# A decoder trunk on eight cores: tokens also loaded turned, the first retention key ahead of the queries

## The chip, the cores and the metric

One Trainium2 chip, all 8 cores. Each core computes 64 of the 512 output tokens, with no exchange between cores: every core reads all the weights and the tokens up to its own from HBM. The metric is the device time of the slowest core in microseconds (us), as the median of repeated executions. A profile is of one execution and shows the slowest core unless another is named.

## What is computed

The reference adds a mixer and an expert layer to the residual stream, between RMS norms:

```python
a = rmsnorm(h, norm1_w)                         # 528 tokens: 16 learned ones, then 512
proj = a @ w_in                                 # keys, queries, values, output gates, input and forget gates
h_m = mlstm_heads(mq, mk, mv, i_pre, f_pre)     # 4 heads, stabilised by running maxima
ret = retention_heads(rotary(rq), rotary(rk), rv)   # 4 heads, fixed decays
y = concat(head_norm(sigmoid(mo) * h_m), silu(rg) * head_norm(ret))
h = h + y @ w_out
t = rmsnorm(h, norm2_w)
# 8 heads: scores of 2 x 128 keys, best 16 sums, 16 experts for each head and token
h = h + sum(softmax(top) * gelu(u_e . t) * v_e)
out = rmsnorm(h, final_norm_w)
```

A chunkwise recurrence in the reference is one causal sum over all earlier tokens, and that is how the kernel computes it.

## The kernel before

Each core holds 544 token rows (padding, learned tokens, then its own 64 last), in one tile of 32 rows and four of 128, numbered 0 to 4. `NORM_OF` is the order in which they are treated: tile 4, which has the core's own tokens, first, then 0 to 3. Products of activations and of keys are made of fp32 values split into a high part (fp32r) and a low rest: `three` (L993) issues three matmuls for each product, high by high, high by low, low by high.

There is no scheduler. Each engine has its own list of instructions, written by hand, which it works through in that order; semaphores tie the lists together, and an instruction that waits holds up all that is behind it on its engine. SyncE (SP) issues the loads. Weight blocks of 128 x 1024 (512 KB) go through a ring of 8 places, `raw`; `load_block` (L356) waits until the block 8 uses earlier has been read.

The stages, with their lines:

1. *Norm and turn.* The norm's gain is spread over the partitions by two matmuls (L1037). For each token tile: ScalarE sums the squares and makes the reciprocal root (`token_rstd`, L491 to 498), VectorE multiplies the rows by root and gain (`norm_rows`, L713), TensorE turns the tile by 8 transposes (`turn_rows`, L1020), ScalarE rounds it to the high part and VectorE makes the rest (`high_xt`, `low_xt`). Between the tiles stand the core's own 64 columns times the 8 query blocks (`own_columns_times`, L1012 to L1017), each as its block lands.
2. *Gates, first key, memory queries.* 32 matmuls make the rows of the input and forget gates (L1058). The queries are turned (L1079). `retention_keys(0)` is 48 matmuls (L996, in `three`). Then the own queries times the turned memory key weights (L1090), and `retention_keys(1)` in two halves with the transposes L1102 between them. ScalarE's `split_high` (L508) makes a key block's high part once it has landed, GpSimd's `split_low` (L430) the rest. Between them VectorE works through the gate rows, 4 partitions x 544: bias, log of the sigmoid, running sum, running maximum (L753 to 771).
3. *Scores.* `memory_scores(0)` and `(1)`, 48 matmuls each, `spread_gates` (L1116), `retention_scores(0)` (L1131), then `retention_keys(2)` and `(3)`. VectorE's `turn_keys` (L780) rotates each key.
4. *Probabilities.* `turn_probs` (10 transposes, L1149), the output gates (`own_columns_times` of 8 blocks), `retention_scores(1)`; then `weighted_tokens` (L1167), probabilities times token rows, which begins at L1175, and values, output weights, expert queries.
5. *Experts.* VectorE picks the experts (`route`). GpSimd issues 64 gathers of 128 rows x 8 KB (L463), through 9 places; for each, VectorE makes a dot product (L955), ScalarE a gelu and a diagonal, TensorE the weighted sum (L1332).

Of the kernel before, what the change touches and what calls it, by code (L numbers as in the profile page):

```python
# [58 lines left out]
BIG = slice(1, KT)  # L59
S_BANK = [4, 6]  # L60
U_BANK = [0, 2]
OWN_AT = 288
R_BANK = [4, 0]
TURN_BANK = 6
TURN_SMALL = 4
KHALF = TOK // 2
# [32 lines left out]
PX_BANKS = [[2, 3, 0, 1], [5, 7, 6, 4]]  # L99
O_BANK = 5  # L100
V_BANK = [2, 1]
Y_BANK = 3
# [5 lines left out]
PQ_SLOT = [14, 10]  # L108
# [11 lines left out]

def ring_use(b):

    if b < B_V:
        return b
    if B_WO <= b < B_PQ:
        return b - NH
    return None

RINGED = [b for b in range(B_END) if ring_use(b) is not None]  # L130

def mixer_peer_kernel(nc, x_keys, x_own_in, w_blocks, w_gates, gate_bias, head_gain_in, gain1_in, gain2_in, final_gain,
                      keys_in, consts_in, gate_consts, rope_in, ret_in, w_experts, out):
    ctx = ExitStack()
    with ctx:
# [19 lines left out]
        one_row = sb("one_row", [1, P])  # L156
# [13 lines left out]
        with ExitStack() as mixer_rows:  # L170
            xn_h = sb("xn_h", [P, KT, D], F32R, mixer_rows)
            xn_l = sb("xn_l", [P, KT, D], F32R, mixer_rows)
            with ExitStack() as region:
                xf = sb("xf", [P, KT, D], scope=region)
                gain_row = sb("gain_row", [1, D], scope=region)
                junk = sb("junk", [P, D], scope=region)
                wg = sb("wg", [P, KD, G_ROWS], scope=region)
                wg_split = sb("wg_split", [P, KD, 2, G_ROWS], F32R, region)
            with ExitStack() as region:
                krot = sb("krot", [P, 2, TOK], scope=region)  # L180
                pr_h = sb("pr_h", [P, KT, HQ], F32R, region)
                pr_l = sb("pr_l", [P, KT, HQ], F32R, region)
                kshift = sb("kshift", [P, 2, TOK], scope=region)
                prob = sb("prob", [P, 2, TOK], scope=region)
                with ExitStack() as inner:
                    g_rows = sb("g_rows", [MH, 4, TOK], scope=inner)
                pm_h = sb("pm_h", [P, KT, HQ], F32R, region)
                pm_l = sb("pm_l", [P, KT, HQ], F32R, region)
# [4 lines left out]
        for i, slot in enumerate(PQ_SLOT):  # L193
# [3 lines left out]
        sb("row_place", [P, 2 * KT * D + max(4 * TOK + 5 * KT * HQ, (KT + 2) * D + 3 * KD * G_ROWS)])  # L197
# [52 lines left out]
        first_loaded, wg_loaded, const_loaded, rope_loaded, table_loaded = (  # L250
            sem(n) for n in ("first_loaded", "wg_loaded", "const_loaded", "rope_loaded", "table_loaded"))
        res_loaded, stored = sem("res_loaded"), sem("stored")
        ident_ready, gain_spread = sem("ident_ready"), sem("gain_spread")
# [3 lines left out]
        w_used, k_hi, k_lo, k_done, k_turned = (sem(n) for n in ("w_used", "k_hi", "k_lo", "k_done", "k_turned"))  # L257
        act_step, dve_step = sem("act_step"), sem("dve_step")
        nt_r, nt_xn, nt_tr, nt_hi, nt_lo, own_xn, own_tr, xq_act, xq_dve, xn_hi, xn_split = (sem(n) for n in ("nt_r", "nt_xn", "nt_tr", "nt_hi", "nt_lo", "own_xn", "own_tr", "xq_act", "xq_dve", "xn_hi", "xn_split"))
# [24 lines left out]
        def norm_banks(n):  # L284

            b = 2 * (n % 2)
            return ps[:, b:b + 2, :].rearrange("p b (k c) -> p (b k) c", c=P)

        def own_columns(b):

            ks = slice(b * KD // 2, (b + 1) * KD // 2)
            return xq[:, ks, :], norm_banks(0)[:, ks, OWN0:OWN0 + NQ]

# [3 lines left out]
        def weighted_bank(g, b):  # L297

            return paT[:, g, 2 * b:2 * b + 2, :].rearrange("p k n -> p (k n)"), ps[:, PX_BANKS[g][b], :]

# [44 lines left out]

        turned_big = ps[:, TURN_BANK:TURN_BANK + 2, :].rearrange("p b (t n) -> p (b t) n", n=HQ)
        turned_small = ps[FIRST_ROWS, TURN_SMALL, 0:HQ]

# [6 lines left out]
        def _(sp):  # L355
            def load_block(b):  # L356
                n = ring_use(b)
                if n >= RING:
                    before = RINGED[n - RING]
                    if before in B_KR:  # L360
                        sp.wait_ge(k_lo, B_KR.index(before) + 1)
                    else:
                        sp.wait_ge(w_used, blocks_used(before))
# [5 lines left out]
            sp.dma_start(gain_row[:, :], gain1_in).then_inc(first_loaded, 16)  # L369
            load_tokens(KT - 1)  # L370
            load_tokens(0)
            load_tokens(1)
            load_block(B_Q)
            load_block(B_Q + 1)
            load_tokens(2)
            load_block(B_Q + 2)
            load_tokens(3)
            load_block(B_Q + 3)
            load_block(B_Q + 4)
            sp.dma_start(wg[:, :, :], w_gates).then_inc(wg_loaded, 16)  # L380
            sp.dma_start(gb[:, :], gate_bias).then_inc(wg_loaded, 16)
            for b in range(B_Q + 5, B_Q + KD):
                load_block(b)
            load_block(B_KR[0])
            sp.dma_start(consts[:, :], consts_in).then_inc(const_loaded, 16)
            sp.dma_start(gconst[:, :], gate_consts).then_inc(const_loaded, 16)
            for b in range(B_KM, B_KR_LAST):
                load_block(b)
            sp.dma_start(rope[:, :, :], rope_in).then_inc(rope_loaded, 16)
            for b in range(B_KR_LAST, B_O + 1):  # L390
                load_block(b)
            sp.dma_start(ret[:, :, :], ret_in).then_inc(table_loaded, 16)
            sp.dma_start(head_gain[:, :, :], head_gain_in).then_inc(table_loaded, 16)
            sp.dma_start(keys_t[:, :, :], keys_in).then_inc(table_loaded, 16)
            for b in range(B_O + 1, B_V):
# [3 lines left out]
            for h in range(NH):  # L399
                sp.dma_start(wv[:, h, :], w_blocks[B_V + h, :, :]).then_inc(wv_loaded[h // MH], 16)  # L400
# [3 lines left out]
            for b in range(B_WO, B_PQ):  # L404
# [21 lines left out]
        def _(pool):  # L426
# [6 lines left out]
            nc.gpsimd.memset(one_row[:, :], 1.0).then_inc(ident_ready, 1)  # L433
            nc.gpsimd.memset(ident[:, :], 1.0).then_inc(ident_ready, 1)
            for n, way in enumerate((1, -1)):
                pool.wait_ge(ident_ready, n + 2)
# [3 lines left out]
            split_low(0)  # L440
# [32 lines left out]
        def _(act):  # L473
# [10 lines left out]
            def high_xt(n):  # L484
                if n == 0:
                    act.wait_ge(xq_dve, 1)
                else:
                    act.wait_ge(nt_tr, n + 1)
                nc.scalar.copy(xt_h[:, :, tile_cols(NORM_OF[n])], norm_banks(n)[:, :, 0:ROWS[NORM_OF[n]]]).then_inc(nt_hi, 1)

            def token_rstd(n):  # L491
# [4 lines left out]
                link(nc.scalar.activation(junk[0:r, :], xf[0:r, t, :], ACT.Square, accum_out=sums[0:r, t:t + 1]))  # L496
                link(nc.scalar.activation(sums[0:r, t:t + 1], sums[0:r, t:t + 1], ACT.Ln, bias=EPS, scale=1.0 / D))
                nc.scalar.activation(rstd[0:r, t:t + 1], sums[0:r, t:t + 1], ACT.Exp, scale=-0.5).then_inc(nt_r, 1)  # L498

            def high_rows(n):  # L500

                t = NORM_OF[n]
                act.wait_ge(nt_xn, n + 1)
# [15 lines left out]
            token_rstd(0)  # L519
            token_rstd(1)  # L520
            act.wait_ge(own_tr, 1)
            nc.scalar.copy(*own_columns(0)).then_inc(xq_act, 1)
            high_xt(0)
            token_rstd(2)
            high_xt(1)
            token_rstd(3)
            high_xt(2)
            token_rstd(4)
            high_xt(3)
            act.wait_ge(wg_loaded, 32)  # L530
            nc.scalar.copy(wg_split[:, :, 0, :], wg[:, :, :]).then_inc(wg_hi, 1)
            high_xt(4)
# [901 lines left out]
```

## Time and profile before

| | |
|---|---|
| median of 3 runs | 354.61 us (354.26 to 354.61) |
| the profiled execution | 356.7 us; span of its slowest core 354.7 us, of all cores 351.8 to 354.7 us |
| TensorE busy | 258.1 us, 73% of the span |
| VectorE, ScalarE, GpSimd busy | 181.9, 103.6, 80.5 us |
| moved by DMA | 101.96 MB, of which gathers 67.11 MB |
| chain that ended last | DMA 50%, TensorE 33%, VectorE 6%, ScalarE 4% |

A row of the timeline or of the chain of waits gives the start and the length in us, then engine, operands and line, `x` the number of instructions taken together. PE is TensorE's matmuls, PEld its weight loads, ACT ScalarE, DVE VectorE, POOL GpSimd. What stands in brackets is how long the engine had been idle before, and what ended that. A row of the windows gives, for a stretch of time, each engine's busy time, then the granted clock of TensorE as a share of full speed, the share of time that the DMA engines worked, and GB/s. Matmul records overlap each other, so the time of many is read from the chain and not from the sum of their lengths.

### The profile page before, as it was taken

The page shows a single profiled execution, that of the slowest core. Times are in us where ns is not written, and L with a number is a line of the kernel's source. Part 1 is how long each engine was busy: PE and PEld are TensorE (multiplying, and loading weights), DVE is VectorE, ACT ScalarE, POOL GpSimd, SP SyncE. Part 2 cuts the span into 40 slices and gives each one's busy share as a digit, 9 for nine tenths or more (in the row PEclk, how much of TensorE's full clock was granted, in tenths as well). Part 3 has the DMA queues.
Part 4 walks back from the last instruction along what each step waited for, and adds up shares of the span by engine and source line. Part 5 has one row for each costly group of instructions (what it writes and reads, how often), then busy time and mean ns, then how long its engine had stood idle before and what let it go on. Part 6 is the DMA issues. An engine that isn't in the chain of part 4 may idle for free.

```text
span 354.7 us, 3814 instructions; the slowest of 8 cores (351.8 to 354.7 us)
## 1 busy us (share of the span) xinstructions
PE 258.1 (73%) x1412; PEld 132.7 (37%) x1412; DVE 181.9 (51%) x415; ACT 103.6 (29%) x258; POOL 80.5 (23%) x78
## 2 busy tenths in 40 slices
PE   4888999999999999677656652666636565566854
PEld 1437689895899966342101000100001000000211
DVE  1676698235512023879633379642399334444351
ACT  4576341101232114215312224211224122221223
POOL 1002221010000000721733330833322433334000
PEclk9999999999999999899955555855555855555799
DMA  7999975015999996699999999999999999999991
GB/s 180 324 294 322 325 191 201 3 59 147 287 323 338 340 335 221 189 317 336 335 331 345 330 341 348 337 339 313 331 342 318 340 333 333 340 334 341 346 332 56
DMA packets 19757, 101.96 MB, mean 287 GB/s; under 512 B 2293, under 2 KB 2549, under 8 KB 11802
## 3 DMA queue, kind: packets, MB, share of 16 engines
q0 software_dynamic: 9504, 67.11, 56.1%
q1 hardware_dynamic: 10154, 34.47, 30.7%
q8 instruction: 11, 0.18, 0.2%
q10 hardware_dynamic: 80, 0.13, 0.2%
q14 instruction: 8, 0.07, 0.1%
HBM read 101.45 MB, written 0.26 MB: 287 GB/s over the span
## 4 chain that ended last, share of the span: by engine, by line
DMA 50%; PE 33%; DVE 6%; ACT 4%; issue 2%; POOL 2%; SPq 2%; DVEq 0%
DMA rows<-in_w_experts,eidx 41%; PE ps L996 13%; DMA raw<-in_w_blocks 9%; PE ps L1332 4%; PE ps L1278 3%; PE ps L1017 2%; DVE rows L955 2%; PE ps L1231 2%; POOL rows L463 2%; PE ps L1190 2%; PE ps L1264 1%; PE ps L1291 1%; SPq L364 1%; ACT diag L665 1%; PE ps L1175 1%
## 5 line engine op out<-in xcount | busy, mean ns | idle before, releaser
L1332 PE MATMUL ps<-rows,diag 128*64 128x512 f32 x256 | 104.5, 921 | 74.3 <-ACT diag L665 73.7
L955 DVE SCALAR_TENSOR_TENSOR rows<-rows,hg 128x1024 f32<-128x1024 f32 x64 | 77.8, 1228 | 84.5 <-DMA rows<-in_w_experts,eidx 84.3
L463 POOL DMA_INDIRECT rows<-in_w_experts,eidx x62 | 66.0, 1064 | 180.8 <-PE ps L1332 104.3
L1332 PEld LDWEIGHTS ps<-rows,diag 128*64 128x64 f32 x256 | 18.0, 184 | 160.3 <-ACT diag L665 153.9
L660 ACT ACTIVATE acts<-dots,rstd 128x1 f32<-128x1 f32 x64 | 18.8, 294 | 123.3 <-DVE rows L955 122.8
L430 POOL TENSOR_TENSOR wk_l<-raw,wk_h 128x1024 fp32r<-128x1024 f32 x4 | 9.6, 2392 | 61.1 <-ACT wk_h L513 61.1
L665 ACT ACTIVATE diag<-gmask,acts 128x64 f32<-128x64 f32 x64 | 22.3, 348 | 2.1
L1017 PE MATMUL ps<-raw,xq 128*64 128x512 f32 x64 | 17.4, 670 | 4.1 <-DMA raw<-in_w_blocks 4.1
L996 PE MATMUL ps<-xt_h,wk_h 128*128 128x272 f32 x64 | 18.8, 294 | 0.6 <-POOL wk_l L430 0.6
L996 PE MATMUL ps<-xt_h,wk_l 128*128 128x272 f32 x64 | 18.5, 289 | 0.0
L996 PE MATMUL ps<-xt_l,wk_h 128*128 128x272 f32 x64 | 18.4, 288 | 0.0
L996 PEld LDWEIGHTS ps<-xt_h,wk_h 128*128 128x128 f32 x64 | 12.1, 188 | 1.9 <-POOL wk_l L430 1.5
L996 PEld LDWEIGHTS ps<-xt_l,wk_h 128*128 128x128 f32 x64 | 12.1, 188 | 0.0
L996 PEld LDWEIGHTS ps<-xt_h,wk_l 128*128 128x128 f32 x64 | 12.0, 188 | 0.0
L718 DVE SCALAR_TENSOR_TENSOR xf<-xf,rstd,ps 128x1024 f32<-128x1024 f32 (+2 forms) x6 | 6.5, 1100 | 9.8 <-ACT rstd L498 9.7
L575 ACT COPY paT<-ps 128x512 f32<-128x512 f32 x8 | 4.7, 587 | 18.4 <-PE ps L996 18.4
L996 PE MATMUL ps<-xt_h,qp_h 128*128 128x272 f32 x32 | 9.4, 293 | 0.4 <-DVE qp_l L778 0.4
L996 PE MATMUL ps<-xt_h,qp_l 128*128 128x272 f32 x32 | 9.2, 289 | 0.0
L996 PE MATMUL ps<-xt_l,qp_h 128*128 128x272 f32 x32 | 9.2, 288 | 0.0
L1017 PEld LDWEIGHTS ps<-raw,xq 128*64 128x64 f32 x64 | 4.3, 149 | 13.0 <-issue 6.6
L996 PE MATMUL ps<-pm_h,xn_h 128*128 128x256 f32 x32 | 9.1, 283 | 0.0
L996 PE MATMUL ps<-pr_h,xn_h 128*128 128x256 f32 x32 | 9.1, 283 | 0.0
(234 smaller groups left out, 411.6 us busy)
## 6 DMA issues: line engine op xcount, KB each, us to landing
raw<-in_w_blocks SPq DMA_DIRECT2D x32, 512.0 KB, 15.0
wv<-in_w_blocks SPq DMA_DIRECT2D x16, 512.0 KB, 11.5
pq<-in_w_blocks SPq DMA_DIRECT2D x8, 512.0 KB, 11.7
xf<-in_x_keys SPq DMA_DIRECT2D x4, 512.0 KB, 9.1
rows<-in_w_experts,eidx POOLq DMA_INDIRECT x62, 23.4
rope<-in_rope SPq DMA_DIRECT2D x1, 544.0 KB, 16.4
ret<-in_ret SPq DMA_DIRECT2D x1, 544.0 KB, 10.4
wg<-in_w_gates SPq DMA_DIRECT2D x1, 256.0 KB, 14.0
```

The source lines that it names most:

```text
L430: nc.gpsimd.tensor_tensor(wk_l[:, h % 2, :], raw[:, ring_use(B_KR[h]) % RING, :], wk_h[:, h % 2, :].bitcast(F32), ALU.subtract).then_inc(k ...
L463: nc.gpsimd.indirect_dma_start(out=rows[:, n % GRING, :, :].rearrange("p a d -> p (a d)"), out_offset=None, in_=w_experts, in_offset=bass. ...
L660: link(nc.scalar.activation(acts[:, i, k:k + 1], dots[:, i, k:k + 1], ACT.Gelu, scale=norm2))
L665: nc.scalar.mul(diag[:, n % DRING, :], gmask[:, i % 2, k, :], acts[:, i, k:k + 1]).then_inc(diag_ready, 1)
L718: nc.vector.scalar_tensor_tensor(xf[0:r, t, cols], xf[0:r, t, cols], rstd[0:r, t:t + 1], gain1[0:r, cols], ALU.mult, ALU.mult).then_inc(do ...
L955: nc.vector.scalar_tensor_tensor(rows[:, n % GRING, 0, :], rows[:, n % GRING, 0, :], 1.0, hg[:, :], ALU.mult, ALU.mult, accum_out=dots[:, ...
L996: ins = nc.tensor.matmul(out_ap, s_, m_, start=first and i == 0, stop=last and i == 2)
L1017: ins = nc.tensor.matmul(column_tile(bank, half), xq[:, k, :], w[:, half * 512:(half + 1) * 512], start=k == 0, stop=k == KD - 1)
L1190: ins = nc.tensor.matmul(column_tile(V_BANK[g], odd)[:, pair(j)], paT[:, g, k, h * NQ:(h + 1) * NQ], w[h][:, k * P:(k + 1) * P], start=k = ...
L1231: ins = nc.tensor.matmul(column_tile(OUT_BANK[group], half)[:, 0:2 * P], y[:, h, :], w[:, at:at + 2 * P], start=False, stop=h == NH - 1)
L1278: ins = nc.tensor.matmul(column_tile(4 + i % 2, second)[:, 0:2 * P], xt2[:, 2 * part + k // 2, k % 2, :], w[second][:, 2 * k * P:2 * (k + ...
L1332: ins = nc.tensor.matmul(column_tile(6, half), diag[:, n % DRING, :], rows[:, n % GRING, 1, half * 512:(half + 1) * 512], start=False, sto ...
```

## The change

The tokens are loaded a second time, already turned (`x_cols`, four loads of 557 KB). The gain is applied on the partitions of the turned copy, and the reciprocal root is no longer applied to tokens at all: it goes onto the probabilities (`token_rstd`, `token_rstd_sq`), the gate rows, the core's own queries and output gates (`own_rstd`). The five row transposes, the gain's spread and `norm_rows` go.

```diff
@@ SP @@
-            sp.dma_start(gain_row[:, :], gain1_in).then_inc(first_loaded, 16)
...
+            sp.dma_start(gain_col[:, :], gain1_in).then_inc(first_loaded, 16)
+            load_block(B_KR[0])
+            for n in range(KD // 2):
+                sp.dma_start(x_cols[:, 2 * n:2 * n + 2, :], x_turned[:, 2 * n:2 * n + 2, :]).then_inc(xt_loaded[n], 16)
...
             sp.wait_ge(k_done, RH)
-            for h in range(NH):
-                sp.dma_start(wv[:, h, :], w_blocks[B_V + h, :, :]).then_inc(wv_loaded[h // MH], 16)
...
+            for b in range(B_WO, B_WO + 5):
+                load_block(b)
+            sp.wait_ge(s_done, 2)
+            for h in range(NH):
+                sp.dma_start(wv[:, h, :], w_blocks[B_V + h, :, :]).then_inc(wv_loaded[h // MH], 16)
+            for b in range(B_WO + 5, B_PQ):
                 load_block(b)
@@ ACT @@
+            def high_cols(k):
...
+                nc.scalar.mul(xt_h[:, k, :], x_cols[:, k, :], gain_col[:, k:k + 1]).then_inc(nt_hi, 1)
...
+            act.wait_ge(w_used, KD)
+            nc.scalar.mul(q_rows, ps[:, Q_BANK, :], own_rstd[:, 0:1]).then_inc(q_rows_ready, 1)
+            act.wait_ge(g_an, 1)
+            link(nc.scalar.activation(gt, gt, ACT.Exp))
+            nc.scalar.activation(gt, gt, ACT.Ln, bias=1.0).then_inc(g_ln, 1)
@@ DVE @@
+            def low_cols(k):
+                dve.wait_ge(nt_hi, k + 1)
+                nc.vector.scalar_tensor_tensor(xt_l[:, k, :], x_cols[:, k, :], gain_col[:, k:k + 1], xt_h[:, k, :].bitcast(F32),
+                                               ALU.mult, ALU.subtract).then_inc(nt_lo, 1)
...
+            dve.wait_ge(g_ln, 1)
+            link(nc.vector.scalar_tensor_tensor(gf, gf, 0.0, gt, ALU.min, ALU.subtract))
+            link(nc.vector.tensor_tensor(gf, gf, live, ALU.mult))
+            link(nc.vector.tensor_tensor_scan(gt, one, gf, 0.0, ALU.mult, ALU.add))
+
             dve.wait_ge(q_ready, 1)
...
@@ PE @@
+            pe.wait_ge(ident_ready, 3)
+            for n in range(WARM_FIRST):
+                nc.tensor.matmul(ps[:, OWN_RSTD_AT[0], 0:P], ident[:, :], ident[:, :], start=True, stop=True)
+
+            pe.wait_ge(k_first, 1)
+            for k in range(KD):
+                pe.wait_ge(nt_lo, k + 1)
+                w = slice(k * P, (k + 1) * P)
+                for c in range(2):
+                    cols = slice(c * KHALF, (c + 1) * KHALF)
+                    ins = three(ps[:, c, 0:KHALF], (wk_h[:, 0, w], wk_l[:, 0, w]), (xt_h[:, k, cols], xt_l[:, k, cols]), k == 0, k == KD - 1)
```

`WARM_FIRST` is 10. `turn_probs` of both groups now stands ahead of `weighted_tokens`; the probabilities are weighted tile by tile, 4 + 2 instructions on ScalarE and 5 on VectorE for a group. `read_weighted` is two instructions of 128 x 256 with the gain for one of 128 x 512 without. The places of the first two expert query loads change sides (`PQ_SLOT`), and with them the gather that waits for the second one's use, from the 6th to the 8th.

The changed kernel's lists show what follows what. On SP, the loads from the first on (`gain`: the norm's gain; `raw`: weight blocks; `xf`: token rows). Before:

```order
L369 DMA gain_row<-in_gain 1x1024
L367 DMA xf<-in_x_keys 128x1024
L367 DMA xf<-in_x_keys 32x1024
L367 DMA xf<-in_x_keys 128x1024
L364 DMA raw<-in_w_blocks 128x1024 x2
L367 DMA xf<-in_x_keys 128x1024
L364 DMA raw<-in_w_blocks 128x1024
L367 DMA xf<-in_x_keys 128x1024
```

and now:

```order
L381 DMA gain_col<-in_gain 128x8
L376 DMA raw<-in_w_blocks 128x1024
L384 DMA x_cols<-in_x_turned 128x1088 x4
L385 DMA wg<-in_w_gates 128x512
L376 DMA raw<-in_w_blocks 128x1024
L387 DMA rope<-in_rope 128x1088
L376 DMA raw<-in_w_blocks 128x1024
L379 DMA xf<-in_x_keys 128x1024
L379 DMA xf<-in_x_keys 32x1024
L379 DMA xf<-in_x_keys 128x1024 x3
L376 DMA raw<-in_w_blocks 128x1024
```

The first key's block and the turned tokens stand ahead of all else; the rows come behind three key blocks, and the eight query blocks behind the fourth.

On TensorE, between the queries' transposes and the memory queries (L1079, now L1095; L1090, now L1121). Before:

```order
L1079 MATMUL ps<-ident,hx 128x128 [waits q_rows_ready]
L1079 MATMUL ps<-ident,hx 128x128 x3
L996 MATMUL ps<-xt_h,wk_h 128x272 [waits k_lo]
...
L1090 MATMUL ps<-raw,qT 64x512 [waits w_loaded4,q_ready,w_loaded3,g_an,w_loaded2,w_loaded1]
L1090 MATMUL ps<-raw,qT 64x512 x7
```

and now:

```order
L1095 MATMUL ps<-ident,hx 128x128 [waits q_rows_ready]
L1095 MATMUL ps<-ident,hx 128x128 x3
L1106 MATMUL ps<-krot,qrot 64x272 [waits rot_ready,g_an]
L1106 MATMUL ps<-krot,qrot 64x272 x3
L1121 MATMUL ps<-raw,qT 64x512 [waits w_loaded7,w_loaded6,q_ready,w_loaded5,w_loaded4]
L1121 MATMUL ps<-raw,qT 64x512 x3
L1121 MATMUL ps<-raw,qT 64x512 [waits pr_ready]
```

A key's 48 matmuls stood behind the transposes; now the first retention scores stand there, and wait for the rotated queries.

## Rows read from the trace of the kernel before

**Rows 1.** The cores: span and mean granted clock, four of eight.

```profile
core 0: 353.2 us, clock 0.787
core 1: 354.2 us, clock 0.788
...
core 3: 354.5 us, clock 0.788
...
core 5: 354.7 us, clock 0.796
```

**Rows 2.** The chain of waits on core 5: start, length, what.

```profile
25.95 15.40 DMA raw<-in_w_blocks
...
43.02 0.67 ACT g_rows L546
43.77 1.67 DVE g_rows L764
...
46.21 1.29 DVE g_rows L766
...
53.31 6.25 PE ps L996 x48
...
68.34 1.07 PE ps L1140 x8
...
81.69 1.09 PE ps L1149 x10
82.79 7.02 PE ps L1017 x32
...
90.72 0.32 PE ps L1175
```

**Rows 3.** The windows, core 5, from 12 us to the weighted tokens.

```profile
12.00:91.00 79.00, 74.20 (x488) 55.54 (x489) 48.93 (x69) 28.45 (x48) 9.57 (x4) 1.00 0.65 206
```

**Rows 4.** The timeline, core 5, then core 0: ScalarE's first work on token tile 2.

```profile
15.00 1.06 ACT L496 ACTIVATE junk<-xf 128x1024 f32<-128x1024 f32 x1 [1.48 <-DMA xf<-in_x_keys]
...
14.52 1.06 ACT L496 ACTIVATE junk<-xf 128x1024 f32<-128x1024 f32 x1 [0.28 <-DMA xf<-in_x_keys]
```

**Rows 5.** Groups of instructions, core 5, 0 to 91 us: shapes, count, busy, mean ns.

```profile
L430 POOL TENSOR_TENSOR wk_l<-raw,wk_h 128x1024 fp32r<-128x1024 f32 x4 | 9.6, 2392 | 61.1 <-ACT wk_h L513 61.1
...
L791 DVE TENSOR_TENSOR krot<-krot,kshift 128x544 f32<-128x544 f32 x4 | 2.9, 726 | 0.1
...
L558 ACT ACTIVATE prob<-ps,own_col 128x544 f32<-128x544 f32 x2 | 1.4, 716 | 6.4 <-PE ps L1128 6.4
...
L800 DVE TENSOR_TENSOR tmp<-qT,rope 64x256 f32<-64x256 f32 x2 | 0.8, 421 | 0.0
```

**Rows 6.** The chain of waits on cores 0, 1 and 3, in this order: the weighted tokens' first.

```profile
88.17 0.32 PE ps L1175
...
88.63 0.32 PE ps L1175
...
89.17 0.32 PE ps L1175
```

**Rows 7.** Core 5: the first gather (timeline), and the gathers' stretch (windows).

```profile
142.08 1.09 POOL L463 DMA_INDIRECT rows<-in_w_experts,eidx  x1 [69.57 <-DVE eidx L907]
...
200.00:320.00 120.00, 68.12 (x154) 11.41 (x152) 65.55 (x170) 30.33 (x84) 41.43 (x38) 0.56 0.99 335
```

**Rows 8.** The timeline of TensorE on core 5 around its longest idle time before 160 us.

```profile
148.07 0.41 PE L1286 MATMUL ps<-ident,query_rows 128*128 128x128 f32 x2 [3.22 <-ACT query_rows L623]
...
149.87 4.59 PE L1278 MATMUL ps<-wv,xt 128*64 128x256 f32 x32
...
157.57 3.67 PE L1278 MATMUL ps<-wv,xt 128*64 128x256 f32 x32
```

**Rows 9.** The windows of core 5, then of core 2, after that idle time.

```profile
148.00:152.00 4.00, 3.69 (x18) 2.42 (x20) 2.73 (x15) 0.97 (x4) 3.10 (x4) 0.57 0.98 289
...
148.00:152.00 4.00, 3.28 (x28) 1.97 (x24) 3.69 (x24) 0.81 (x3) 2.10 (x3) 1.00 1.02 283
```

More of the change, by code:

```diff
@@ new lines, in _ @@
+            for t in range(KT):
+                bank, at = ROWS_AT[t]
+                nc.scalar.copy(rstd_row[:, tile_cols(t)], ps[0:MH, bank, at:at + ROWS[t]])
+            for dst, bank in ((slice(0, G_FIRST), 6), (slice(G_FIRST, TOK), 7)):
+                for gate, row in ((gf, F_ROW), (gi, 0)):
+                    part = slice(row, row + MH)
+                    last = nc.scalar.copy(gate[:, dst], ps[part, bank, 0:dst.stop - dst.start])
+            last.then_inc(g_hi, 1)
+            act.wait_ge(own_r_ready, 2)
@@ L745, in _ @@
-            gi, gf, gt, one = (g_rows[:, n, :] for n in range(4))
-            live = gconst[:, 0:TOK]
-            dve.wait_ge(g_mm, 1)
-            dve.wait_ge(const_loaded, 32)
-            g_parts = ((slice(0, G_FIRST), 6), (slice(G_FIRST, TOK), 7))
-            for dst, bank in g_parts:
-                for gate, row in ((gf, F_ROW), (gi, 0)):
-                    part = slice(row, row + MH)
-                    last = nc.vector.tensor_scalar(gate[:, dst], ps[part, bank, 0:dst.stop - dst.start], gb[part, :], None, ALU.add)
@@ L754, in _ @@
-            link(last)
-            for dst, bank in g_parts:
-                for gate, row in ((gf, F_ROW), (gi, 0)):
-                    part = slice(G_ROWS + row, G_ROWS + row + MH)
-                    last = nc.vector.tensor_tensor(gate[:, dst], gate[:, dst], ps[part, bank, 0:dst.stop - dst.start], ALU.add)
-            link(last)
-            nc.vector.scalar_tensor_tensor(gt, gf, -1.0, gf, ALU.mult, ALU.min).then_inc(g_an, 1)
-            link(nc.vector.memset(one, 1.0))
-            dve.wait_ge(g_ln, 1)
@@ new lines, in _ @@
+            dve.wait_ge(gb_loaded, 16)
+            dve.wait_ge(const_loaded, 32)
+            for dst, bank in ((slice(0, G_FIRST), 6), (slice(G_FIRST, TOK), 7)):
+                for gate, row in ((gf, F_ROW), (gi, 0)):
+                    part = slice(G_ROWS + row, G_ROWS + row + MH)
+                    last = nc.vector.tensor_tensor(gate[:, dst], gate[:, dst], ps[part, bank, 0:dst.stop - dst.start], ALU.add)
+            link(last)
+            link(nc.vector.tensor_tensor(g_rows[:, 0:2, :], g_rows[:, 0:2, :], rstd_row.unsqueeze(1).broadcast_to([MH, 2, TOK]), ALU.mult))
```

484 lines of the change are left out of this document (238 added, 246 removed).

## The prediction

> **What bounds the kernel now.** I began with the cores [rows 1]: they end within 1.5 us of each other, core 5 last at 354.7. The profiled execution took 356.7 us, 2.0 more than its span; the median of the runs is 354.6. So the sum below is a difference, made on the span and taken off the median.
>
> The chain of waits shows two halves. From the first gather at 142.08 on, the DMA engines work without a pause: share 0.99 at 335 GB/s over 120 us [rows 7]. 67.1 MB at that rate are 200 us, and they decide the second half. Nothing in the change alters a byte of it, so what the change is worth is by how much earlier the first gather goes out, and what of that the shared memory gives back. Before it the chain is TensorE's: from 53.31 to the weighted tokens at 90.72 [rows 2], and on from there. Between 12 and 91 us TensorE is busy 74.2 of 79 us, while DMA works 0.65 of the time [rows 3]. So in the first half TensorE's own work and its few waits are the bound. Ahead of 53.31 the chain runs through the second key's block, which landed at 41.35 (25.95 + 15.40), and through the gates' rows, whose exponent stood behind that block's split on ScalarE.
>
> The cores differ: the weighted tokens begin at 90.72 on core 5 but at 88.17, 88.63 and 89.17 on cores 0, 1 and 3 [rows 2, 6], and yet these end 1.5, 0.5 and 0.2 us before it [rows 1]. 2.5 us of a late start became 1.5 us at the end. What only core 5 gains is therefore worth little to the slowest core: cores 1 and 3 are next.
>
> **What happens between the first load and the weighted tokens.** I rebuild TensorE's list for core 5.
>
> *First key.* The last pair of turned columns is complete when 2.76 MB have been loaded (one block, 0.52, and four of 0.56). Before, the third big tile of token rows completed 2.75 MB and was there at 15.00 [rows 4]; I take the same. ScalarE needs 0.72 for 128x544 and VectorE 0.73 [rows 5]; the second of the pair leaves VectorE at 15.0 + 0.72 + 2 x 0.73 = 17.2. One of eight blocks of a key is 6.25/8 = 0.8 [rows 2]: the first key is done at 18.0. Seven of eight lie beside the loads.
>
> *Gates, keys 1 to 3, queries.* The 32 gate matmuls, at 6.25/48 = 0.13, take 4.2: 22.2. Two keys, 12.5: 34.7. Their blocks are not late: by 10.6 MB at 41.35 and 2.75 at 15.00 the loads run at 0.30 MB/us, so the second and third key blocks (3.5 and 4.6 MB) are there at 17.6 and 21.2, a split of 1.05 on ScalarE and 2.39 on GpSimd [rows 5] ahead of use. Six small matmuls for the root, an estimate of 0.6, then the fourth key, to 41.5. Its block (7.4 MB, 30.5) waits on ScalarE behind five sums of squares and the roots, to about 32.3, and leaves GpSimd at 34.8: just in time. The eight query blocks, 7.0 [rows 2], end at 48.5; the last (11.8 MB) is there at 45.2, when 47.6 will do.
>
> *The wait.* ScalarE reads the queries (0.6), TensorE turns them (0.6): 49.7. Then the first scores want the rotated queries. VectorE's list has the gates' rows ahead of the rotation, and these wait for exponent and logarithm, which ScalarE does only after it has read the queries: 49.1 + 2 x 0.67 = 50.4. Minimum, mask and running sum take 3.73 (43.77 to 47.50) [rows 2], the rotation 2 x 0.42 [rows 5] and two of 128x256 at about the same: 1.7. That is 55.9. TensorE stands still for 6.2 us. Before, a key's 48 matmuls stood there.
>
> *The rest.* Retention scores 1.1, memory queries 3.6 (16 records, half of L1017's 32), a read of 0.6, 16 transposes 1.8, four gate blocks 3.5, two memory score groups 2 x 6.25, gate spreads 2.5, four more gate blocks 3.5, scores 1.1, turns 2.2 [rows 2, 5]: 32.4, or 88.3. The tile by tile weighting (about 2.6 behind the first turns) lies beside the second turns and two gate blocks. Against 90.72 that is 2.4 earlier. The turns of the retention probabilities, 1.09 [rows 2], no longer stand between the weighted tokens. Core 5 would gain 3.5 us.
>
> On core 0 the same token tile was there 0.5 us earlier than on core 5 [rows 4]; for cores 1 and 3 I assume as much, so their weighted tokens would begin at 87.9: cores 0, 1 and 3 gain 0.3, 0.7 and 1.3, and the 1.09: 1.4 to 2.4.
>
> *Edits that I cost at nothing.* The second load of tokens, 2.2 MB or 7 us of DMA: DMA has 35% of these 79 us to spare. The later load of values (4.2 MB, at the end of the memory scores): needed 20 us on, landed in 13. Five output blocks ahead of them: used only at 129. The expert query places: gathers are issued 1.2 us apart, and the old wait had ended before its turn. If the landing order is wrong instead, the cover of the fourth key (0.3 us) is the first to go.
>
> *The clock.* TensorE's longest idle time in the first half was 3.22 us. After it core 5's clock was 0.57 of full over 4 us, at 1.2 GHz in place of 2.4 for most of them [rows 9]; 32 matmuls took 4.59 against 3.67 [rows 8]. 4 x 0.43 is 1.7 us lost. Core 2, with 3.2 us idle as well, kept 1.00 [rows 9]. The new gap is 6.2. The cost has the bounds 0 (core 2) and, if the clock is twice as late to come back, 3.4; I take 1.5, near core 5, since the gap is the longer one. The Trainium skill, "TensorE: Matmul & The Clock Gate", "Why this matters for your kernels", says that idle gaps between bursts of matmuls put the clock back to half. Core 5 agrees with it and core 2 does not; by that rule all cores would lose here, by core 2 none.
> There is a second gap: the ten early matmuls end near 4 us and the first key starts near 10. The work behind it is paced by the loads, so a half clock costs nothing until its blocks take 1.6 for a pair's 1.8; bounds 0 and 4 (the end of the first key and the gates at half), I take 0.2.
>
> **Sum.** Cores 0, 1, 3: 1.4 to 2.4 less 1.7, so 0.3 slower to 0.7 faster; core 5: 1.8 faster. With core 5 no longer late and only part of a shift passed on, the slowest core gains about 0.8: 354.6 - 0.8 = **353.8 us**. 0.2%, 0.7 us, is about what a measurement of this kernel can tell from no change; the forecast lies on that line.
>
> **The rivals.**
> *Full gain.* The clock holds, as on core 2, or the rotation comes sooner. Then 1.5 to 2.4 on all cores, and as much as 3.5 with the loads sooner than on core 5: 352.0, down to 350.5. For it: TensorE was at 1.00 throughout 12 to 91 us [rows 3]. Against: no idle time there was half as long.
> *Slower by the clock at both gaps.* If the half clock of the first gap lasts while the first key waits for its pairs, all 48 matmuls and part of the gates run at half: up to 4 us later at 22, and nothing behind it has slack to take that up, since the gates' rows hang on the queries. With 1.7 us or more lost there beyond my terms, it is slower than before; full size 354.6 + 3 = 357.5. It decides once the first key ends after 20 us.
> *Slower by a late block.* ScalarE's list is full: sums, roots, splits and 6 rounding instructions before it reads the gates' rows. If the token rows land 3 us late (they come behind 4.6 MB), the fourth key waits, and all behind it: 356.
> *It does not do what it says.* The shared memory takes back what the earlier start gives, since all cores start their gathers together: 354.6. For it: 2.5 us became 1.5 across cores [rows 1, 6]. Against: 335 GB/s stays the same from 200 to 320 us whoever started first.
>
> **How the numbers follow.** The forecast case has 0.44, and spreads 352.8 to 355.2: half of it beyond 0.2% faster, most of the rest within. Full gain 0.2, faster. Clock at both gaps 0.17, slower. Late block 0.1, slower. No effect 0.09, same. Faster 0.22 + 0.2 = 0.42; same 0.17 + 0.09 = 0.26; slower 0.05 + 0.27 = 0.32. The range leaves out the far half of the full gain and of the slower cases: 350.8 to 357.3.
>
> **What would show it.** The first key done at 18, the gates at 22; keys 1 and 2 without a wait to 35. TensorE idle for about 6 us ahead of the first retention scores, ended by VectorE's rotation, and a clock below 1 behind it. The weighted tokens at 89 to 90 on all cores, closer together than now, and the first gather near 140. The gathers' rate unchanged. It is wrong if that idle time is under 3 us or elsewhere, if the first key ends after 20, or if DMA ends a TensorE wait between 18 and 88.

## The result, and the profile after

| | before | after |
|---|---|---|
| comparable executions | 354.26 to 356.35 us | 357.96, 358.86, 359.43 us |
| ratio, 95% interval | | 1.0107, 1.0058 to 1.0155 |
| first gather, mean of the cores | 140.0 us | 143.0 us |

The change makes the kernel slower by about 3.8 us, 1.1% (354.6 x 1.0107 = 358.4), where 0.8 us faster was forecast; 358.4 lies above the range. In three of its six executions (368.2 to 368.5 us, the profiled one among them) two neighbouring cores ran at a granted clock of 0.81 from some 60 us on and ended 10 us late, for a cause that stays open; such executions (on one chip 2 of 16 of the kernel before, against 16 of 32 of the first four variants below, on another 14 of 19 of the kernel before) and such cores are left out of every comparison, the rest is called undisturbed, and after is read on cores 0 to 3, 6 and 7 (means over these six).

The chain of waits on core 2, the core that answers best to the plan (start, length, what):

```profile
10.02 8.56 PE ps L1018 x48
18.58 4.03 PE ps L1059 x32
22.61 12.07 PE ps L1018 x96
34.68 1.11 PE ps L1084 x10
...
36.10 6.22 PE ps L1018 x48
42.32 7.04 PE ps L1039 x32
...
49.76 0.69 ACT hx L574
...
53.27 1.29 DVE g_rows L805
56.48 2.08 PE ps L1106 x8
58.56 3.98 PE ps L1121 x16
...
75.33 2.02 PE ps L1163 x8
77.36 1.01 PE ps L1039 x4
78.37 6.22 PE ps L1018 x48
```

L1018 is `three` (keys, memory scores), L1059 the gates, L1084 the small matmuls of the root (with two more on L1087, left out here), L1039 the own columns (queries, output gates), L1106 the retention scores, L1121 the memory queries, L1163 the gates' spread. The plan came out up to 49: first key, gates, three keys and queries follow one another without a wait (queries end at 49.4; the working said 48.5). Then TensorE waits for the rotation, as forecast; the waits of TensorE on core 2 from 50 to 100 us name it (us in total, times, longest):

```profile
PE ps L1106 <- DVE qrot L812: 5.3, 1, 5.3
PE ps L1095 <- ACT hx L574: 1.2, 1, 1.2
PE ps L1132 <- ACT og L583: 0.7, 1, 0.7
PE ps L1197 <- DVE pm_h L834: 0.3, 1, 0.3
```

What was not forecast in its size is seen on the chain of core 0, from the same place on:

```profile
56.72 2.08 PE ps L1106 x8
58.80 5.49 PE ps L1121 x16
...
77.06 2.03 PE ps L1163 x8
79.09 1.12 PE ps L1039 x4
80.21 7.62 PE ps L1018 x48
```

The same 16 matmuls L1121 take 5.49 there and 3.98 on core 2, the same 48 matmuls L1018 7.62 and 6.22. The windows show why. For each stretch: busy time and instructions of PE, PEld, DVE, ACT, POOL, then the granted clock, the DMA share and GB/s. Core 0, then core 2:

```profile
8.00:16.00 8.00, 5.42 (x27) 5.45 (x28) 6.43 (x10) 6.10 (x9) 0.00 (x0) 0.57 1.00 315
...
52.00:56.00 4.00, 0.00 (x0) 0.00 (x0) 3.86 (x6) 0.92 (x2) 0.00 (x0) 0.57 1.02 294
56.00:60.00 4.00, 3.28 (x12) 1.68 (x14) 1.60 (x4) 0.00 (x0) 0.00 (x0) 0.50 0.95 315
...
79.00:84.00 5.00, 5.00 (x24) 4.06 (x24) 1.09 (x4) 0.84 (x2) 0.00 (x0) 0.66 0.99 384
...
8.00:16.00 8.00, 5.98 (x29) 6.01 (x30) 6.31 (x10) 6.03 (x10) 0.00 (x0) 0.57 1.00 304
...
56.00:60.00 4.00, 3.52 (x14) 1.80 (x16) 1.64 (x3) 0.01 (x1) 0.00 (x0) 0.56 0.84 273
...
79.00:84.00 5.00, 5.00 (x42) 5.00 (x41) 0.00 (x0) 0.00 (x0) 0.00 (x0) 1.00 0.50 138
```

```profile
16.25 1.97 PE L1031 MATMUL ps<-ident,xf 128*128 128x128 f32 x8
...
19.39 1.09 PE L1031 MATMUL ps<-ident,xf 128*128 128x128 f32 x8
...
8.00:16.00 8.00, 4.76 (x25) 4.79 (x26) 5.33 (x8) 4.96 (x8) 0.00 (x0) 1.00 1.00 308
...
14.32 0.43 PE L1018 MATMUL ps<-xt_l,wk_h 128*128 128x272 f32 x1
...
14.90 0.29 PE L1018 MATMUL ps<-xt_l,wk_h 128*128 128x272 f32 x1
```

The weighted tokens (L1197) begin at 91.16 on core 2 and 94.39 on core 0, against 88.17 to 90.72 before [rows 2, 6]; the first gather goes out at 141.45 and 144.70, its latest on any undisturbed core 144.75 against 142.08 [rows 7]:

```profile
141.45 1.09 POOL L473 DMA_INDIRECT rows<-in_w_experts,eidx  x1 [109.18 <-DVE eidx L929]
...
144.70 1.09 POOL L473 DMA_INDIRECT rows<-in_w_experts,eidx  x1 [111.84 <-DVE eidx L929]
```

From 200 to 320 us the gathers run at 339 GB/s on core 2; before, 335 on core 5 [rows 7].

### The profile page after: what moved, and what is told of

Its sections match the earlier page's. It is cut to its first block, busy times and chain, and to the rows that moved or that the text cites. A ratio compares the mean times of both kernels' runs of the same rounds, so it can differ in the third digit from the quotient of the medians.

```text
span 366.4 us, 3824 instructions; the slowest of 8 cores (351.8 to 366.4 us)
## 1 busy us (share of the span) xinstructions
PE 271.1 (74%) x1400; PEld 144.4 (39%) x1400; DVE 177.7 (48%) x418; ACT 111.0 (30%) x282; POOL 84.7 (23%) x76
## 4 chain that ended last, share of the span: by engine, by line
DMA 43%; PE 40%; DVE 7%; issue 3%; ACT 3%; POOL 2%; POOLq 0%; SPq 0%; ACTq 0%; DVEq 0%
DMA rows<-in_w_experts,eidx 35%; PE ps L1018 18%; DMA rows<-in_w_experts,last_sides 6%; PE ps L1039 4%; PE ps L1353 4%; PE ps L1252 2%; DVE rows L977 2%; PE ps L1212 2%; POOL rows L473 2%; DMA x_cols<-in_x_turned 2%; PE ps L1285 1%; PE ps L1121 1%; PE ps L1059 1%; PE ps L1106 1%; PE ps L1170 1%
## 5 line engine op out<-in xcount | busy, mean ns | idle before, releaser
L1353 PE MATMUL ps<-rows,diag 128*64 128x512 f32 x256 | 106.2, 938 | 72.0 <-ACT diag L698 70.8
L473 POOL DMA_INDIRECT rows<-in_w_experts,eidx x62 | 72.3, 1165 | 224.6 <-DVE eidx L929 121.4
L1018 PE MATMUL ps<-xt_h,wk_h 128*128 128x272 f32 x64 | 19.8, 310 | 4.6 <-DVE xt_l L742 4.6
L1018 PE MATMUL ps<-xt_h,wk_l 128*128 128x272 f32 x64 | 19.6, 306 | 0.0
L1018 PE MATMUL ps<-xt_l,wk_h 128*128 128x272 f32 x64 | 19.5, 305 | 0.0
L1039 PE MATMUL ps<-raw,xq 128*64 128x512 f32 x64 | 16.7, 663 | 0.0
L1018 PEld LDWEIGHTS ps<-xt_h,wk_h 128*128 128x128 f32 x64 | 13.3, 207 | 4.9 <-issue 4.9
L1018 PEld LDWEIGHTS ps<-xt_l,wk_h 128*128 128x128 f32 x64 | 13.2, 207 | 0.0
L1018 PEld LDWEIGHTS ps<-xt_h,wk_l 128*128 128x128 f32 x64 | 13.2, 206 | 0.0
L442 POOL TENSOR_TENSOR wk_l<-raw,wk_h 128x1024 fp32r<-128x1024 f32 x3 | 7.2, 2405 | 24.6 <-ACT wk_h L537 24.6
L608 ACT ACTIVATE paT<-ps,gain_col 128x256 f32<-128x256 f32 x16 | 6.7, 471 | 17.4 <-PE ps L1018 17.4
L1018 PE MATMUL ps<-xt_h,qp_h 128*128 128x272 f32 x32 | 10.7, 333 | 0.0
L776 DVE TENSOR_TENSOR kshift<-ps,rope 64x544 f32<-64x544 f32 x8 | 5.8, 722 | 9.3 <-PE ps L1059 6.2
L1018 PE MATMUL ps<-xt_l,qp_h 128*128 128x272 f32 x32 | 10.3, 321 | 0.0
L1018 PE MATMUL ps<-xt_h,qp_l 128*128 128x272 f32 x32 | 10.3, 321 | 0.0
L1018 PE MATMUL ps<-pr_h,xn_l 128*128 128x256 f32 x32 | 9.7, 303 | 0.0
L1018 PE MATMUL ps<-pr_l,xn_h 128*128 128x256 f32 x32 | 9.7, 303 | 0.0
L1018 PE MATMUL ps<-pm_l,xn_h 128*128 128x256 f32 x32 | 9.7, 303 | 0.0
```

What stands on the lines that cost most here:

```text
L442: nc.gpsimd.tensor_tensor(wk_l[:, h % 2, :], raw[:, ring_use(B_KR[h]) % RING, :], wk_h[:, h % 2, :].bitcast(F32), ALU.subtract).then_inc(k ...
L473: nc.gpsimd.indirect_dma_start(out=rows[:, n % GRING, :, :].rearrange("p a d -> p (a d)"), out_offset=None, in_=w_experts, in_offset=bass. ...
L608: ins = nc.scalar.mul(paT[:, g, k, :], ps[:, PX_BANKS[g][b], (k % 2) * HQ:(k % 2 + 1) * HQ], gain_col[:, k:k + 1])
L776: nc.vector.tensor_tensor(halves(kshift[b, slot, :]), src[a], halves(rope[a, 1, :]), ALU.mult)
L1018: ins = nc.tensor.matmul(out_ap, s_, m_, start=first and i == 0, stop=last and i == 2)
L1039: ins = nc.tensor.matmul(column_tile(bank, half), xq[:, k, :], w[:, half * 512:(half + 1) * 512], start=k == 0, stop=k == KD - 1)
```

## The experiments

Two theories stood at first. **The clock**: the pauses make TensorE run at half clock over work that has no slack. **The waits**: the pause itself and a late low part of the probabilities cost the time, the clock little. A third, that shared memory decides when the kernel ends whoever starts first, was put beside both.

### Fill the pause, fill the start

```diff
@@ e1_fill_gap
             pe.wait_ge(g_an, 1)
+            for n in range(28):
+                nc.tensor.matmul(ps[:, R_BANK[0], 0:P], ident[:, :], ident[:, :], start=True, stop=True)
             retention_scores(0)
@@ e2_fill_start
-WARM_FIRST = 10
+WARM_FIRST = 31
```

> The change, with 28 matmuls of the identity with itself (128x128, into the bank of the first retention scores, free by then; about 0.2 us each at full clock) ahead of the wait for the rotated queries. They add no work to the result and fill about 5.7 us of the 7 us in which TensorE stood still on core 2 from 49.4 to 56.5. Nothing that the rotation waits for moves, so the scores still begin near 56.5. Theory A (the pause costs its clock): the scores L1106 take 1.1 us in place of 2.1, the memory queries L1121 3.6 in place of 4.0 to 5.5, no core shows 0.5 behind the pause or at 78 to 84, and the weighted tokens begin 1.5 to 2.5 us earlier: near 357 us, 1.5 less than the change. Theory B (the pause itself, not the clock, is the cost): under 0.3 us less. If the two cores at 0.81 from 62 us on also come from the pause, no run of this kernel is near 368; if they come from how much the cores do at once, the extra work leaves them as often or oftener.

> The change, with 31 early matmuls of the identity in place of 10, so that TensorE works until about 9.9 us and has no pause of 4.2 us ahead of the first key. Theory A (the half clock at the first key, 8 to 15 us, costs little, as the loads pace it): first key done at 18.0 in place of 18.6, at most 0.6 us less in all, 358. Theory B (it costs up to 2 us): first key done by 17, 356.5. The third: the cores enter the state of 0.81 of clock because of this start; then no run is near 368.

*Pause filled:* one undisturbed execution, 356.95 us. On core 2 the chain now reads:

```profile
52.20 6.25 PE ps L1112 x56
58.46 1.07 PE ps L1106 x8
59.53 3.46 PE ps L1123 x16
```

L1112 is the filler; scores and memory queries take 4.5 us in place of 6.1 (core 2) and 7.6 (core 0), the clock is 1.00 from 48 to 64 us on all eight cores. The filler overran the pause by 0.9 us, so the gain is net of that. Two undisturbed cores, 3 and 7, still fell to half clock later (0.54 and 0.72 at 78 to 84): that fall is not an after-effect of the pause. Theory A holds for the pause's clock. The late fall and the spread of the cores stay open.

*Start filled:* 357.56, 358.33 and 359.68 us, ratio to before 1.0126 (1.0065 to 1.0186): no gain. Yet the first key ends (read from the gates' first matmul) at 17.9 in the mean of the eight cores, in place of 19.0. Of these 1.1 us 0.8 were lost again between the first memory scores and the weighted tokens, where now six of eight cores show a clock below 1, two of six in the change; the first gather is at 142.8 in the mean. Neither theory had this. All eight cores of the change ran the first key at half clock up to 14.8 us or later, core 7 too, as the spacing of its matmuls shows; so I put the 1.1 us down to the half clock of the start, which is more than theory A's 0.6 and less than theory B's 2.

### Less waiting, and one wait that was none

```diff
@@ e4_exp_ahead (ScalarE)
+            act.wait_ge(g_an, 1)
+            link(nc.scalar.activation(gt, gt, ACT.Exp))
+            nc.scalar.activation(gt, gt, ACT.Ln, bias=1.0).then_inc(g_ln, 1)
+            nc.scalar.activation(rstd_row, rstd_row, ACT.Ln).then_inc(g_log, 1)
             act.wait_ge(own_r_ready, 2)
             act.wait_ge(w_used, KD)
             nc.scalar.mul(q_rows, ps[:, Q_BANK, :], own_rstd[:, 0:1]).then_inc(q_rows_ready, 1)
-            act.wait_ge(g_an, 1)
...
@@ e5_cover_probs (TensorE, output gate blocks 0 to 3 | 4 | 5 | 6, 7 become 0, 1 | 2 | 3 | 4 to 7)
-            own_columns_times(B_O, O_BANK, range(0, 4))
+            own_columns_times(B_O, O_BANK, range(0, 2))
...
-            own_columns_times(B_O, O_BANK, range(6, KD))
+            own_columns_times(B_O, O_BANK, range(4, KD))
```

> The change, with ScalarE's exponent and logarithms of the gate rows ahead of its read of the own queries. Theory A (the rotation is late by VectorE's list behind the exponent): g_rows' exponent begins at 45.8 in place of 50.4, VectorE's minimum, mask and running sum are done at 49.9 in place of 54.6, the rotation begins with the queries' read at about 51 and the scores L1106 at 52.9 in place of 56.5; TensorE's idle time falls from 7 to about 3 us, the first gather goes out 3.5 to 4.5 us earlier (near 138) and the time is about 354.5, level with the kernel before. Theory B (shared memory gives the start back): the first gather comes 3.5 us earlier and the time falls by under 1 us, to 357.5 or more.

> The change, with the output gates' blocks dealt out 2, 1, 1 and 4 in place of 4, 1, 1 and 2, so that four of them (3.5 us) in place of two stand between the turned probabilities and the weighted tokens. TensorE's work is the same. Theory A (the low parts of the memory probabilities were late by 1.5 us): the wait ahead of L1197 goes from 1.5 us to nothing, none comes at the memory scores, and the weighted tokens begin near 89.7 in place of 91.2 on core 2: about 357, 1.5 less. Theory B (an earlier wait takes its place, at the first memory scores or at the gates' spread, whose inputs were covered by the blocks taken away): the weighted tokens begin within 0.3 us of the change, time the same.

*Exponent ahead:* 355.05 and 356.47 us, about 3 less than the change's three, where 4 had been expected of a pause that did shrink from 5.3 to 2.6 us. On core 2:

```profile
53.47 2.08 PE ps L1106 x8
55.56 5.19 PE ps L1121 x16
...
73.50 2.03 PE ps L1163 x8
75.52 1.41 PE ps L1039 x4
76.93 7.35 PE ps L1018 x48
```

The scores start 3.0 us earlier, and scores and memory queries take 7.3 us: 1.2 of the 3.0 are gone by their end, and 1.5 more go behind the spreads (1.41 + 7.35 for 1.01 + 6.22). A pause of half the length costs more clock here (7.3 against 6.1): core 2 is back at full clock at about 59 us in both kernels, so more of the slow stretch lies on work and less on idle time. Core 2 overstates it. In the mean of the six cores that waited for no load, scores and memory queries take 6.9, against 6.6 in the change: the clock costs 2.4 us where it cost 2.0. The first gather, 141.1 in the mean, is 1.9 earlier and not 3.5 to 4.5.

*More cover for the probabilities:* my expectation rested on a misreading. I had taken the time from the reading of the turned probabilities to L1197 as a wait of 1.5 us; the view of the waits above gives it 0.3, since the last output gates ran until 90.8. That wait went, nothing else did: the first gather is at 143.1 in the mean, the change's 143.0. Ten executions from 356.62 to 357.86 us give a ratio of 1.0059 (1.0031 to 1.0088), which overlaps the change's interval. That is theory B.

### The second fall, and everything at full clock

The late fall comes behind L1160 and L1163: the two spreads of the gates, matmuls that contract over 4 rows, now side by side (0.33 + 2.02 us). Before, the second one stood apart.

```diff
@@ e7_spread_apart
-            own_columns_times(B_O, O_BANK, range(0, 4))
+            own_columns_times(B_O, O_BANK, range(0, 3))
...
             spread_gates(0)
-            spread_gates(1)
-            own_columns_times(B_O, O_BANK, range(4, 5))
+            own_columns_times(B_O, O_BANK, range(3, 5))
             pe.wait_ge(d_exp, 1)
-            memory_scores(1)
+            memory_scores(1, [0])
+            spread_gates(1)
+            memory_scores(1, [1])
```

`e6_ahead_filled` is e4_exp_ahead with the loop of e1_fill_gap, 12 times; `e9_no_half_clock` is e7_spread_apart with that loop 26 times and `WARM_FIRST = 31`.

> The exponent ahead of the query read (as in e4_exp_ahead) and 12 identity matmuls (2.5 us) in the 2.6 us that were left of the pause there. In e4_exp_ahead the scores began 3 us earlier than in the change, but then scores and memory queries took 7.2 us on core 2 (53.5 to 60.7), 4.6 at full clock in e1_fill_gap. Theory A (a pause of 2.6 to 3 us costs as much clock as one of 7, since the half clock then lies on work in place of on idle time): with it filled they take 4.6 us, the weighted tokens begin 1.5 to 2.5 us earlier than in e4_exp_ahead, near 89.0, and the time is 354. Theory B (the half clock there has another cause): no change to e4_exp_ahead, 355.8.

> The change, with the second gates' spread moved from right behind the first (2.1 us of matmuls that contract over 4 rows only) to between the halves of the second memory scores, as it stood apart from the first in the kernel before; one output gate block moves behind the first spread in its place. TensorE's work is the same. Theory A (the two spreads in a row lead to the second fall of the clock, 0.5 at 76 to 80, by which the second memory scores take 7.4 to 7.8 us in place of 6.3 on some cores: 0, 7 in the change, six in e2_fill_start, seven in e4_exp_ahead): no core shows it, all take 6.3 + 1.1, the weighted tokens begin at 91.2 to 93.0 on all cores and the slowest gains up to 1.5 us: 357. Theory B (it is an after-effect of the pause at 50): some cores still show it, and the time is 358.4.

> The change with the pause filled (26 identity matmuls), the start filled (31 early ones) and the spreads apart, nothing else moved: the waits stay, only the clock is at full. Theory A (the sum of the clock's costs is about 3 us on the slowest core): weighted tokens at 89.5 to 90.5 on all cores, first gather at 140, time 355 to 355.5, level with the kernel before. Theory B (the clock costs little on the slowest core): 357 or more.

*Ahead and filled:* 353.38 and 354.97 us, on undisturbed cores weighted tokens at 88.6 in the mean, e4_exp_ahead's at 90.8. Core 2, whose clock was 1.00 from 48 to 70 us:

```profile
52.95 1.07 PE ps L1106 x8
54.02 3.46 PE ps L1123 x16
...
70.23 2.14 PE ps L1165 x8
72.37 1.91 PE ps L1039 x4
74.27 6.77 PE ps L1018 x48
```

The clock falls here too, right behind the spreads L1165: the next four matmuls take 1.91 in place of 1.01. No pause had gone before.

*Spreads apart:* none of the seven executions (366.0 to 368.0 us) was undisturbed, so there is no time to compare, but the clock is plain. On none of the six undisturbed cores does it fall between 70 and 90 us, though all fell behind the pause. Core 2, whose clock was 0.50 from 52 to 60 us:

```profile
75.67 1.11 PE ps L1164 x4
76.78 1.87 PE ps L1039 x8
78.65 3.21 PE ps L1018 x24
81.86 1.11 PE ps L1164 x4
```

In the four further kernels with the spreads apart (`e8` to `e11`) no undisturbed core shows the second fall either; in the six with them side by side, some did in each. Theory A.

*Everything at full clock:* the clock is 1.00 on all eight cores from 8 to 90 us. 354.68 us in its one undisturbed execution; weighted tokens at 89.2 to 91.0, first gather 140.2 in the mean, which is before's 140.0. The rotation is still waited for, behind work of no use, and the kernel is level with the one before. The cores end together, at 350.3 to 352.9 us.

So the half clock, at the start, behind the pause and behind the spreads, is what made the change slower than this. The change's weighted tokens begin 2.8 us later in the mean (92.7 to 89.9), 3.95 on core 0 (94.39 to 90.44). Of the 2.8, 1.1 are there when the first key ends and 1.6 more when the memory queries have been read. The start's 1.1 is not new with the change, since the kernel before had a half clock there too, beside work that waited for loads; what it cost there was not tried. `e9_no_half_clock` is itself 0.8 longer than need be: its filler overran the pause by 0.4, and from the scores to the weighted tokens it takes 33.6 on core 2 (55.70 to 89.27) where `e1_fill_gap` takes 33.2 (58.39 to 91.58).

### No pause at all

With that settled, the question was what the change's order is worth once the pause holds work of the kernel's own.

```diff
@@ e8_key_in_pause (e4_exp_ahead, e7_spread_apart, WARM_FIRST = 31, and)
-            retention_keys(3)
+            retention_keys(3, [0])
             pe.wait_ge(xq_ready, 1)
             own_columns_times(B_Q, Q_BANK, range(KD))
+            retention_keys(3, [1], range(2))
             pe.wait_ge(q_rows_ready, 1)
...
             ins.then_inc(q_tr, 1)
+            retention_keys(3, [1], range(2, KD))
@@ VectorE: the rotation of the queries ahead of minimum, mask and running sum
@@ e10_query_first (e8, and)
@@ ScalarE: both reads of the queries ahead of the exponent again
@@ VectorE: minimum, mask and running sum behind weigh_retention(0) and turn_keys(2)
@@ e11_query_first_cover (e10, output gate blocks 0, 1 | 2, 3 | 4 | 5 to 7)
```

> No pause, with work of the kernel's own in it: the fourth key in three pieces (24 matmuls ahead of the query blocks, 6 while ScalarE reads the queries, 18 behind the queries' transposes), the exponent ahead of the query read, the rotation ahead of the minimum, mask and sum on VectorE, the spreads apart, 31 early matmuls. Theory A (TensorE's waits and its clock are all that made the change slower): queries done at 46.2 (their last block landed by 45.4), the scores begin at 50.2 in place of 56.5, no half clock behind 16 us, weighted tokens at 83.5, the first gather near 134 and the time 349 to 350: faster than the kernel before by 5 us. Theory B (the loads bound this start): query blocks stall TensorE by 1 to 3 us at 44 to 47, and the time is 351 to 353. Theory C (shared memory gives an earlier start back): first gather near 134 and the time above 353.

> e8_key_in_pause with ScalarE's two reads of the queries ahead of the exponent again, and on VectorE the gates' minimum, mask and sum behind the first retention weighting and the third key's rotation. In e8_key_in_pause TensorE stood idle 1.7 to 2.0 us behind the sixth of the key's matmuls, since the exponent (2 us) stood ahead of the query read, and on four cores the clock fell to half behind it. Theory A (that pause is all that is left): queries read at 46, turned by 46.9, scores at 49.2 to 50.5 in place of 51.4 to 53.7, clock 1.00 on all undisturbed cores from 8 us on, weighted tokens at 83.5 to 84.8 (85.7 to 87.3), first gather 134 to 135; undisturbed cores end 1.5 to 2 us earlier, at 345 to 347, the time 348.5. Theory B (another wait takes its place: the memory queries for the weighting, or the gates' spread for rows that now come 3 us later): scores at 49.2, weighted tokens not before 85.5, time 350. Theory C (the gathers give it back): gather at 134.5, time unchanged at 350.5.

> e10_query_first with the output gate blocks dealt out 2, 2, 1 and 3 in place of 3, 2, 1 and 2, so that one more stands ahead of the weighted tokens. Theory A (the wait there is the 0.34 us that the trace shows, as e5_cover_probs told): it goes, 0.3 us less, no other wait comes. Theory B (the memory scores then wait for the low parts of the memory queries): same time or up to 0.5 us more.

*e8* gave no undisturbed execution (360.3 to 361.3 us); its undisturbed cores began the weighted tokens at 85.7 to 87.3, not 83.5, and ended at 347 to 349. No load was late: the query blocks were through at 45.2 on core 6. I had put the exponent (2 us) ahead of the read of the queries, which was right for the old order and wrong for this one. TensorE's longest wait on core 4:

```profile
PE ps L1096 <- ACT hx L578: 2.0, 1, 2.0
```

Behind this wait, 1.7 to 2.0 us long, the clock fell to half on five of the eight cores (0, 2, 4, 5 and 7), and stayed at full on three.

*e10* takes that away: 348.13, 349.06, 350.28 us. The chain on core 2 has no pause over 0.7 us left:

```profile
38.55 7.04 PE ps L1038 x32
...
45.99 0.70 ACT hx L574
46.73 0.67 PE ps L1095 x4
...
50.02 1.14 PE ps L1107 x8
51.16 3.45 PE ps L1122 x16
```

Weighted tokens at 84.0, first gather at 134.3 in the mean, clock 1.00 on all cores: its theory A. This run also moved the gates' minimum, mask and sum on VectorE, so the two edits are not told apart. Core 7 is late (136.5), by a memory key block that it waits 1.5 us for; there a load is the next bound. *e11*: 348.00 to 349.69 us in five executions, median 348.3, beside 355.07 and 355.46 for the kernel before on the same chip; the first gather 0.3 earlier than e10's. The wait ahead of the weighted tokens is gone, as expected, in a difference that the times can't tell. This version is 2% below the kernel before (348.3 to 355.3) and 3% below the change (358.4).

Over all kernels with a comparable time, the time goes with the first gather (mean of the undisturbed cores of the profiled execution):

| kernel | first gather, mean us | time, undisturbed, us |
|---|---|---|
| e11 | 134.0 | 348.3 (median of 5) |
| e10 | 134.3 | 348.1 to 350.3 |
| e6 | 138.9 (4 cores) | 353.4, 355.0 |
| before | 140.0 | 353.3 to 356.9 (14, with the first four experiments) |
| e9 | 140.2 | 354.7 |
| e4 | 141.1 | 355.1, 356.5 |
| e1 | 142.2 (6 cores) | 357.0 |
| e2 | 142.8 | 357.6 to 359.7 |
| change | 143.0 (6 cores) | 358.0 to 359.4 |
| e5 | 143.1 | 356.6 to 357.9 |

6.0 us earlier at the gather (before to e11) are 7.0 in the time (355.3, the median of the 14, to 348.3). The third theory, and with it the last rival of the prediction, falls: the shared memory gave nothing back.

## Why the prediction was wrong

- **The order up to 49 us**: right; keys 1 and 2 had no wait, and no load ended a wait of TensorE on core 2 between 12 and 49. The sizes were short: the first key ended at 19.0 in the mean, not at 17.5 to 18, and the root took 1.42 us, not 0.6.
- **The pause**: right in place and cause, and shorter than forecast, 5.3 us from the queries' turn to the scores against 6.2. But the turn itself came later, so that the scores began at 57.1 in the mean (56.5 on core 2) where the working has 55.5 for all cores but 5.
- **The rest, "32.4"**: 0.8 short, as `e1_fill_gap` has 33.2 at full clock. The output gates took 7.3 for 7.0, the turns 2.4 for 2.2, the query transposes 2.0 for 1.8, and the wait of 0.3 was not in it.
- **The clock, 1.5 for the pause and 0.2 for the start**: the step that failed, and that decided on the slowest cores, which set the time. The start cost 1.1 (`e2_fill_start`), not 0.2; it is the larger part of what the first key was late by. Scores and memory queries took 6.6 in the mean and 7.6 on core 0 for 4.6 at full clock: 2.0 and 3.0 lost, not 1.5. And **the second fall, behind the two spreads**, 1.5 us on the cores that had it, was not in the working at all. I had read the spreads' new place as free, since their sum of time did not alter.
- **The bounds of the clock**: the range took core 2 of [rows 9] as a case in which a pause costs nothing. In the change all eight cores fell to half behind the long pause. The Trainium skill, "TensorE: Matmul & The Clock Gate", "Why this matters for your kernels", says that gaps between bursts of matmuls put the clock back to half; these traces agree with it on all eight cores of each of the five kernels that left a pause of 2.6 or 5.3 us open at 50 to 58 us, and disagree on core 2 of the kernel before. The rival "Full gain" leaned on the 1.00 of [rows 3] besides, which for the first 6 us of its 79 is only a missing record.
- **The gain at the turns, "1.09"**: right. From the weighted tokens to the first gather core 2 takes 50.3 us; before, core 5 took 51.4 (90.72 to 142.08).
- **The rivals**: "slower by the clock at both gaps", priced up to 357.5 with a chance of 0.17, is nearest to what came, and was 0.9 short; the second fall was not in it. Its point, "once the first key ends after 20 us", was wrong: of the six undisturbed cores one did (core 3, 20.2), and the larger part was lost behind the pause.

The account, from the weighted tokens' start as forecast, 87.9 + 1.7 = 89.6 (cores other than 5). Mean of six: 1.4 for the scores' later start (57.1 - 55.5 less the 0.2 charged; the start's clock is in it), 0.8 for the list, 0.5 for the pause's clock, 0.5 for the second fall (1.5 on two of six): 92.8, and 92.7 was measured. Core 0, the slowest but one: 1.0, 0.8, 1.5 and 1.5: 94.4, and 94.4 was measured. So the start was 3.1 to 4.8 us later than forecast; with the 0.8 that was to be gained, 2.3 to 4.0 us slower, for the measured 3.8.

## What to carry to other kernels

A pause on TensorE costs its length and then its clock, and the clock's part did not shrink with the pause here: 2.0 us in the mean behind 5.3 us, 2.4 behind 2.6. So close a pause whole, with work that is due anyway; a key in three pieces in the pause, with each engine's list in the order that this wants, was worth 6 us here (first gather 140.2 in `e9_no_half_clock`, 134.3 in `e10_query_first`). Two stretches of small matmuls that are moved side by side are a change, though their sum stays the same. And when one engine's order is altered, ask again which item comes first on the others: the exponent ahead of the queries brought the scores 3 us forward in one order and made TensorE wait 2 us in the next. A window that reads 1.00 is worth a look at the matmuls' spacing, as it can stand for a clock that was not recorded.

## What the hardware showed that I had not expected

TensorE's clock fell to half without idle time ahead: behind two spreads of the gates in a row, 2.4 us of matmuls that contract over 4 of 128 rows, and not behind one of 1.1 us. With them side by side some cores fell in each of six kernels, with them apart no undisturbed core in six (the kernel before and `e7` to `e11`). Whether the rows or the time matter was not tried. Nor is it settled why only some cores fell: two of six in the change and with the pause filled, six of eight with the start filled.
